# Probabilities as the stationary operand of attention's value product, with one turn of all pairs at the end

### What does this kernel compute?

```python
o_cmp = jnp.einsum('bkgtn,bknd->btkgd', p_c.astype(v_cmp.dtype), v_cmp)
...
o_slc = jnp.einsum('bkgtn,bktnd->btkgd', p_s.astype(vg.dtype), vg)
...
o_win = jnp.einsum('bkgtn,bknd->btkgd', p_w.astype(vwc.dtype), vwc)
o = gc[..., 0:1] * o_cmp + gc[..., 1:2] * o_slc + gc[..., 2:3] * o_win
...
yb = ob @ w_proj_b
```

### What does the change do?

The turned probabilities of a step (128 keys x 128 rows, four chunks) become the stationary operand and the 64 value columns the moving one, so that a result lies by token: 128 rows x 64 columns, for both heads of the pair at once. Eight such results, one for each pair, fill the 512 columns of bank 7; all pairs' compressed parts are added first, at step 0. After the last step VectorE copies the bank to a new buffer OBT, TensorE turns it with 16 matmuls against the identity (at unit I0) back into bank 7, and VectorE copies that to OBF. Waits and semaphores follow.

```diff
--- before.py
+++ after.py
@@ -196,7 +196,7 @@
 LEVEL_BANK = (7, 6, 5, 5, 6, 5, 6)
 
 
-EVEN_AT = {("qa0", 6): ["glog"], DECAYED_AT: ["past"]}
+EVEN_AT = {("qa0", 6): ["glog"], DECAYED_AT: ["past"], ("I", 0): ["ob"]}
 for place, b in TURN_AT.items():
     EVEN_AT.setdefault(place, []).append(b)
 for place, levels in LEVELS_AT.items():
@@ -351,6 +351,7 @@
         PT = [z("probs_t0", [P, NT, P], F32, 42), z("probs_t1", [P, NT, P], F32, 60)]
         PC = z("probs_cmp", [P, PAIRS, NC], F32, 40)
         PCT = z("probs_cmp_t", [NC, PAIRS, P], F32, 72)
+        OBT = z("ob_by_token", [P, PAIRS, DH], F32, 76)
         OBF = z("ob", [P, PAIRS, OWN], F32, 66)
 
         MS = z("merged", [P, DT, OWN], F32, 20)
@@ -403,8 +404,9 @@
             "own_f_ready", "ln_done", "px_ready", "dec_done", "qk_ready", "lev_done", "att_taken", "eb_ready", "qe_ready"))
         kr_in, kr_zeroed, k_ready, kh_ready, ks_ready = sem("key_partners_in"), sem("key_partners_zeroed"), sem("k_ready"), sem("keys_hi_ready"), sem("keys_parts_ready")
         cs_done, cmax_ready, cexp_done, pc_ready = (sem(n) for n in ("cs_done", "cmax_ready", "cexp_done", "pc_ready"))
-        s_done, max_ready, exp_done, p_ready, v_done_first, v_done, o_ready = (sem(n) for n in (
-            "s_done", "max_ready", "exp_done", "p_ready", "v_done_first", "v_done", "o_ready"))
+        s_done, max_ready, exp_done, p_ready, v_done, o_ready = (sem(n) for n in (
+            "s_done", "max_ready", "exp_done", "p_ready", "v_done", "o_ready"))
+        ob_turned = sem("ob_turned")
         ostd_ready, ot_ready, ot_turned, oa_ready, sm_ready = (
             sem(n) for n in ("ostd_ready", "ot_ready", "ot_turned", "oa_ready", "merge_gates_ready"))
         late_out, late_turned, m_ready, half_moved, gate_taken = (sem(n) for n in (
@@ -635,21 +637,26 @@
                 kv = hp // 2
 
                 pe_.wait_ge(turn_taken, prob_turn_no[k])
+                def o_of(pair):
+                    return ps[:, 7, pair * DH:(pair + 1) * DH]
+
                 if k == 0:
                     pe_.wait_ge(pre_taken, 20)
-                if b == 0:
-
-                    pe_.wait_ge(o_ready, hp)
-                o = [ps[DH * hh:DH * hh + DH, 7, 0:OWN] for hh in range(2)]
-                cols = [slice(OWN * hh, OWN * hh + OWN) for hh in range(2)]
-                if b == 0:
+                    for pair in range(PAIRS):
+                        mm(o_of(pair), PCT[:, pair, :], VC[:, pair // 2, :], pair == 0, False)
+                for c in range(NT):
+                    done = mm(o_of(hp), PT[k % 2][:, c, :], Vb[:, c, b, kv, :], False, b == 1 and c == NT - 1)
+                done.then_inc(v_done, 1)
+
+            def turn_ob():
+
+                pe_.wait_ge(o_ready, 1)
+                for pair in range(PAIRS):
                     for hh in range(2):
-                        mm(o[hh], VC[:, kv, :], PCT[:, hp, cols[hh]], True, False)
-                for c in range(NT):
-                    for hh in range(2):
-                        done = mm(o[hh], Vb[:, c, b, kv, :], PT[k % 2][:, c, cols[hh]], False, b == 1 and c == NT - 1)
-                        if c == NT - 1:
-                            done.then_inc((v_done_first, v_done)[hh], 1)
+                        rows = slice(DH * hh, DH * hh + DH)
+                        o = mm(ps[rows, 7, pair * OWN:(pair + 1) * OWN], OBT[rows, pair, :], con[rows, K_ID + DH * hh:K_ID + DH * hh + DH], True, True)
+                        if pair == PAIRS - 1:
+                            o.then_inc((side_even, ob_turned)[hh], 1)
 
             def level(lev):
                 if lev == 0:
@@ -814,6 +821,8 @@
                         prob_turn_no[k - TURN_LAG] = turns[0]
                 if here == (*DECAYED_AT, 0):
                     past()
+                if here == ("I", 0, 0):
+                    turn_ob()
                 if here == ("pa0", 0, 0):
 
                     pe_.wait_ge(ot_ready, 1)
@@ -1001,7 +1010,7 @@
                         pe_.wait_ge(past_lo, 3)
                     if name[:2] == "pb":
                         if name == "pb0" and q == 0:
-                            pe_.wait_ge(o_ready, PAIRS)
+                            pe_.wait_ge(o_ready, 2)
                         own_whole(u, name, q, OBF, OWN_BANK[name], 3)
                     else:
                         own_whole(u, name, q, XO, OWN_BANK.get(name, 4), 7)
@@ -1200,7 +1209,6 @@
                 turned()
                 prob_turn[k] = turns[0]
                 if k >= 2:
-                    act.wait_ge(v_done_first, k - 1)
                     act.wait_ge(v_done, k - 1)
                 act_fn(flat(PT[k % 2][:]), ps[:, 5, :], ACT.Copy).then_inc(turn_taken, 1)
 
@@ -1341,6 +1349,8 @@
                     j = SIGMOID_AT.index(here)
                     lower, upper = slice(0, OWN), slice(OWN, P)
                     wait_taken(act, "mb3")
+                    if j == 2:
+                        act.wait_ge(o_ready, 2)
                     if j == 0:
                         act.wait_ge(past_done, 1)
                         act.wait_ge(s_done, STEPS)
@@ -1735,11 +1745,9 @@
                 for s in range(2):
                     k = STEP_AT.get((name, q, s) if s else here)
                     if k is not None:
-                        if 0 <= k - VALUE_LAG < STEPS and (k - VALUE_LAG) % 2:
-                            hp = (k - VALUE_LAG) // 2
-                            dve.wait_ge(v_done_first, 2 * hp + 2)
-                            dve.wait_ge(v_done, 2 * hp + 2)
-                            dve.tensor_copy(OBF[:, hp, :], ps[:, 7, 0:OWN]).then_inc(o_ready, 1)
+                        if k - VALUE_LAG == STEPS - 1:
+                            dve.wait_ge(v_done, STEPS)
+                            dve.tensor_copy(flat(OBT[:]), ps[:, 7, :]).then_inc(o_ready, 1)
                         if k < STEPS:
                             maxima(k)
                         if 0 <= k - 1 < STEPS:
@@ -1764,6 +1772,10 @@
                         ts(Vb[:, c].rearrange("p a b c -> p (a b c)"), ps[:, c, :], rt[:, c:c + 1], None, MUL).then_inc(pre_taken, 1)
                 if here in PARTS_AT:
                     rest_att(PARTS_AT.index(here))
+                if here == ("I", 0):
+                    dve.wait_ge(side_even, EVEN_NO["ob"])
+                    dve.wait_ge(ob_turned, 1)
+                    dve.tensor_copy(flat(OBF[:]), ps[:, 7, :]).then_inc(o_ready, 1)
                 if here == ("pb3", 0):
                     dve.wait_ge(ostd_ready, 1)
                     dve.reciprocal(ors[:], ors[:])
```

### What did one profiled run look like?

The page is one execution under the profiler, slowest core; times in us unless marked ns, Lnnn a source line. Parts: engine busy times, 40 slices in busy tenths (PEclk is TensorE's granted clock), DMA queues, the critical chain, the costliest instruction groups (busy, mean ns, idle before and its releaser), DMA issues.

```text
span 920.2 us, 10945 instructions; the slowest of 8 cores (912.6 to 920.2 us)
## 1 busy us (share of the span) xinstructions
PE 845.6 (92%) x4387; PEld 447.4 (49%) x4387; DVE 247.2 (27%) x443; ACT 210.0 (23%) x341; POOL 29.9 (3%) x31
## 2 busy tenths in 40 slices
PE   8999999999999999999999999999998777677765
PEld 6667786656666766567753343323332222111111
DVE  4766444234455444722121020000000000000001
ACT  4624341213332143655211130010000001000000
POOL 5400000000001000000000000000000000000000
PEclk9999999999999999999999988878888999998898
DMA  8978757789879999799999999999999999999993
GB/s 271 336 257 223 210 199 234 270 271 305 289 258 300 311 317 319 232 302 343 327 292 340 334 333 347 338 340 341 340 316 342 346 337 333 343 343 329 344 344 111
DMA packets 58017, 277.58 MB, mean 302 GB/s; under 512 B 6992, under 2 KB 7152, under 8 KB 40496
## 3 DMA queue, kind: packets, MB, share of 16 engines
q1 hardware_dynamic: 57568, 276.09, 90.9%
q0 software_dynamic: 400, 0.80, 0.3%
HBM read 275.03 MB, written 0.52 MB: 299 GB/s over the span
## 4 chain that ended last, share of the span: by engine, by line
PE 73%; DMA 23%; DVE 1%; ACT 1%; SPq 1%; issue 1%; DVEq 0%; ACTq 0%
PE ps L581 72%; DMA w_pair<-in_w 16%; DMA w_raw<-in_w 7%; PE ps L628 1%; DVE w_lo L1452 0%; SPq L492 0%; SPq L503 0%; DVEq L1447 0%; DVE y L1875 0%; ACT w_hi L1083 0%; ACT probs L1154 0%; ACT junk L1230 0%; PE ps L804 0%; SPq L498 0%; SPq L497 0%
## 5 line engine op out<-in xcount | busy, mean ns | idle before, releaser
L581 PE MATMUL ps<-w_pair,h_gained 128*64 128x512 f32 x552 | 150.4, 689 | 15.3 <-DMA w_pair<-in_w 15.3
L581 PE MATMUL ps<-w_pair,hidden 128*64 128x512 f32 x280 | 78.7, 687 | 38.0 <-DMA w_pair<-in_w 37.9
L581 PE MATMUL ps<-x_hi,w_hi 128*128 128x512 f32 x256 | 101.4, 400 | 3.3 <-ACT w_hi L1092 1.6
L1452 DVE TENSOR_TENSOR w_lo<-w_raw,w_hi 128x1024 fp32r<-128x1024 f32 x55 | 72.1, 1321 | 117.9 <-ACT w_hi L1083 117.4
L581 PE MATMUL ps<-x_hi,w_lo 128*128 128x512 f32 x256 | 99.2, 391 | 0.0
L581 PE MATMUL ps<-x_lo,w_hi 128*128 128x512 f32 x256 | 99.0, 391 | 0.0
L581 PEld LDWEIGHTS ps<-w_pair,h_gained 128*64 128x64 f32 x552 | 41.5, 153 | 105.0 <-issue 79.1
L581 PE MATMUL ps<-w_raw,own_x 128*64 128x512 f32 x400 | 91.8, 597 | 0.5 <-DVE merge_gates L1784 0.5
L1083 ACT ACTIVATE w_hi<-w_raw 128x1024 fp32r<-128x1024 f32 x55 | 57.5, 1054 | 77.7 <-DMA w_raw<-in_w 50.7
L581 PEld LDWEIGHTS ps<-w_pair,hidden 128*64 128x64 f32 x280 | 19.8, 150 | 93.9 <-DMA w_pair<-in_w 56.1
L1827 DVE TENSOR_SCALAR up_out<-ps,rstd_h 128x512 f32<-128x512 f32 x11 | 8.3, 751 | 194.6 <-PE ps L581 194.6
(11 more groups left out here) (301 smaller groups left out, 927.2 us busy)
## 6 DMA issues: line engine op xcount, KB each, us to landing
w_pair<-in_w SPq DMA_DIRECT2D x136, 1024.0 KB, 26.4
w_raw<-in_w SPq DMA_DIRECT2D x231, 512.0 KB, 9.5
w_raw<-in_x_tok SPq DMA_DIRECT2D x8, 512.0 KB, 8.8
x_in<-in_x_t SPq DMA_DIRECT2D x7, 512.0 KB, 12.9
x_in<-in_x_t SPq DMA_DIRECT2D x2, 256.0 KB, 5.0
w_raw<-in_w SPq DMA_DIRECT2D x2, 256.0 KB, 5.9
cmp_in_k<-cmp_in_k SPq DMA_DIRECT2D x2, 256.0 KB, 5.6
cmp_in_v<-cmp_in_v SPq DMA_DIRECT2D x2, 256.0 KB, 7.1
```

The lines of the kernel that those rows point to most:

```text
L581: return nc.tensor.matmul(o, l, r, start=start, stop=stop, skip_group_check=True)
L1452: tt(low[r][:], raw[r][:], whi[p][:].bitcast(F32), SUB).then_inc(lo_ready, 1)
```

### How fast was the old version?

| | before |
|---|---|
| median of 3 runs | 921.76 us (921.41 to 941.25) |
| profiled execution | 921.95 us, span 920.2 us on the slowest core (cores 912.6 to 920.2) |
| TensorE matmuls busy | 845.6 us (92%) |
| VectorE, ScalarE busy | 247.2 us, 210.0 us |
| DMA | 277.58 MB, mean 302 GB/s |
| chain that ended last | PE 73%, DMA 23% |

### What happened to the run time?

Change in run time: +0.76%.

The change makes the kernel slower by 0.76%: the ratio to the kernel before is 1.0076, 95% interval 1.0048 to 1.0104, about 7 us. The profiled execution took 926.43 us (span 924.6 us on its slowest core), against 921.95 us (920.2 us) before. The median of its five runs, 945.1 us, holds three executions in which a pair of cores at a lower clock ended some 20 us late; the ratio leaves them out and rests on the other two.

What follows compares the result with a forecast made beforehand. TensorE was taken to pace the attention stage, and saturated DMA the kernel from 404 us. Terms of +4.8 - 0.3 + 1.2 - 1.2 = +4.5 us, a little absorbed, gave 925.5 us, range 921 to 929.5.

Steps and rivals of the forecast that it cites:

- TensorE's loss at full clock: Attention stage and final turn: value steps, compressed part, turn and waits sum to 4.5 us more on TensorE.
- a wide record: Value steps: a matmul with 128-wide stationary operand and 64 moving columns, nothing beside it, takes about 113 ns.
- the turn of h: Existing transposition of h, taken as nearest price for wide records: 32 records in 3.78 us, about 113 ns each.
- The turn of up_out: Existing transposition of up_out, named as a second price for wide records: 8 records in 1.29 us.
- its counter-case: Value steps: wide loads hide behind moving, about 60 ns a record, 0.48 us a step, about 919 us; no separate chance.
- The turn at the end: After the last value step: 32 small paired records add about 1.2 us; first copy hides, second mostly.
- The waits given back: Between pairs in attention: VectorE's eight copies go, and with them 1.2 us of TensorE's waits.
- The compressed part: Attention's compressed products: 2.1 us becomes 1.8 us, as 16 records at 0.113 us.
- The prediction's terms for the stage: Attention stage without the turn: value steps lose 4.8 us, compressed part gains 0.3 us, vanished waits gain 1.2 us.
- Pass-through to the end: TensorE's loss before 400 us delays the saturated DMA stretch and reaches the end nearly one for one.

### Why was the prediction near, and what it missed?

The forecast was slower by about 4 us, 925.5 us with a range of 921 to 929.5. Measured was a ratio of 1.0076 (1.0048 to 1.0104), about 7 us, and the profiled execution at 926.43 us. The direction and the main cause were right. TensorE's loss at full clock was forecast at 4.5 us and was 4.7 us (3.6 us in the attention stage, 1.1 us by the turn at its end); the fall of its clock was not foreseen.

**The main cause is the 128-wide stationary operand of the value products.** Halving the number of matmuls raised a value step from 0.57 to 0.62 us (16 records, 64-wide, two side by side) to 0.91 us (8 records, 128-wide), over 16 steps. From the end of the recurrence's levels to the weighing of x the kernel went from 100.8 to 102.1 us by core to 105.2 us where the clock held. With only the stationary operand split into two 64-wide halves, a step was back at 0.56 us and that stretch at a median of 101.8 us, while the new order by token and the final turn stayed. The prediction had priced a wide record at 113 ns by the turn of h, and a step at 0.90 us: right to 1%. (The 3.78 us of that turn run from the first start to the last end; its 32 starts lie within 3.5 us, which makes 113 ns from one to the next.) The turn of up_out that it named beside it ran at a granted clock of 0.81 and gives no price at full clock.

**Why a wide record takes 114 ns** it put down to nothing running beside it, and left open as its counter-case that wide loads hide behind the moving, at 60 ns a record. With half the moving columns a step stayed at 0.92 us: the moving hides behind the load, and the load sets the pace. The Trainium skill, page "TensorE: Matmul & The Clock Gate", section "LDWEIGHTS (loading the stationary operand)", puts a load at the number of stationary columns over 1.2, in ns; an estimate by it for 128 columns is 107 ns, whatever the partitions. The traces of the wide records come near it: 114 ns between starts for 128 partitions, and 1.93 us for 16 records, 121 ns, for the compressed ones of 32 partitions.

**The turn at the end** was put at 1.2 us with both copies hidden. It took 1.08 us, and without it the first output block came 1.1 us sooner. Right.

**The waits given back** were 1.2 us for the copies of the pairs' results. They are gone, and with them 0.3 us of waits for the softmax. The compressed part was put at 1.8 us and took 1.93 us. The prediction's terms for the stage come to 4.8 - 0.3 - 1.2 = 3.3 us; the stretch of the main cause grew by 3.6 us.

**Pass-through to the end** was put at nearly one for one, a little absorbed by slots landed ahead. With every value product made twice, TensorE had 13.5 us more of stage where the clock held and 1.1 us of turn over a kernel with single products and no turn, 14.6 us, and the time rose by 14.5 us; over the changed kernel it rose by about 13 us. At the size of this change, with the compressed products spread, 3.9 us of stage and 1.1 us of turn make 5.0 us, and the measured ratio of 1.0056 is 5.2 us (4.1 to 6.4). So one for one holds, and whether up to a microsecond is absorbed stays open. The DMA engines, at 0.98 from 391 to 404 us before and 0.74 after, are full from 404 us on in both, and what they missed while TensorE held the slots is paid behind.

**The missed term is TensorE's clock; what it is worth in time is likely, not shown.** The sum took every row at the full clock, since the stage of before ran at 1.00 on all cores. In the changed kernel five of eight cores fell to the 1.2 GHz level between 350 and 365 us, in each of two profiles. Most lost 1.6 us, one 3.1 us and one 4.7 us. Of a third kernel with the same stage, without the turn, two cores fell. Ahead of it TensorE had done 16 compressed records of 32 partitions for 1.9 us and the first wide value step. With the compressed products moved to the heads of their pairs no core fell in the one profile of it, and the kernel took 926.58 instead of 928.98 us, with intervals that overlap. So the block is very likely what sets the fall off in this kernel, though what follows matters too: with the 64-wide halves and the block left whole one core of eight fell, and with every wide value product made twice six did. The Trainium skill, the same page, section "What's actually happening", tells of a clock gate with these two levels, set by how busy the engine has been. The profile's busy time does not tell the two kernels apart: TensorE shows no wait in the block, and the same wait of 0.51 us a microsecond ahead of it as in the spread kernel, which did not fall.

The account: 3.6 us of stage and 1.1 us of turn make 4.7 us. The slowest core of the profiled execution, whose clock held in the stage, agrees with that: its span is 4.4 us longer than that of the slowest core before. On a core that fell, 1.6 us or more of clock make it 6.3 us or more, beside 6.7 and 7.0 us by the ratios of the two series of the changed kernel, whose intervals reach from 4.4 to 9.6 us. When the changed kernel was run again, the slowest core was the one that had lost 4.7 us. What stays open is how often a fallen core sets the time, and the time of the split-halves kernel: 3.5 us over before (1.3 to 5.8), where stage and turn explain 1.3 us.

### What carries over to other kernels?

Count float32 matmuls with few moving columns by their weight loads, not by their number or their moving columns: here one 128-wide record cost 114 ns with 64 or with 32 moving columns, while two 64-wide ones that write different halves of the PSUM partitions went by in about 71 ns together (0.57 us for 16). Where TensorE paces a stage whose reads free the slots of a prefetch ring, and the DMA is full behind it, each microsecond there is nearly a microsecond of the kernel (14.6 us on TensorE cost 14.5 us here), however much TensorE idles later. Gathering small products with few partitions into one block can cost the clock; spread between dense work they cost 0.12 us more for each pair here, and no core fell.

### What did the runs show that was not expected?

- A block of 1.9 us of 32-partition products was followed by a fall of TensorE's granted clock on five of eight cores in each of two profiles and on two in a third with the same stage (1.6 us for most), and on none in the profile of the kernel with the same 16 records spread over the stage.
- Freeing TensorE in the stage made it catch up with the softmax: with 64-wide halves it waited 2.7 us for VectorE where the changed kernel waited 0.2 us for it, so a faster value step would soon be paced by VectorE.
- TensorE waited 75.4 us for paired weight loads behind 404 us, against 53.3 us before, while the time grew by 7 us: at a granted clock of 0.95 to 1.00 instead of about 0.8 between 550 and 700 us it finished its work sooner and waited the more for a DMA that was full either way.
